# Three of four sample tiles meet every expert of a PEER layer, block by block, instead of gathering their own

## The chip, the cores and the metric

The kernel is written for one core of one Trainium2 chip, with its engines programmed one by one: TensorE (PE) multiplies matrices into PSUM, VectorE (DVE), ScalarE (ACT) and GpSimd (POOL) work elementwise, SyncE (SP) issues most of the loads. POOL also issues the indirect DMAs, in which each of 128 partitions reads its own row of a table. Each engine runs its own instructions strictly in the order written, and semaphores tie the engines together. All data are f32. The metric is the device time of one execution in microseconds (us).

## The reference

Two layers, each over a prompt of 128 tokens (one tile of 128) and a sample of 512 tokens (four tiles). A layer mixes tokens (attention and a long convolution) and then retrieves experts, which is where the change lies:

```
q = (xt @ wq).reshape(T, P_HEADS, 2, KEY_HALF)
s = einsum('thpk,hpnk->thpn', q, sub_keys)          # 8 heads x 2 x 128 scores a token
s1, i1 = top_k(s[:, :, 0], 16); s2, i2 = top_k(s[:, :, 1], 16)
cand = s1[..., :, None] + s2[..., None, :];  cidx = i1 * 128 + i2
top, pos = top_k(cand, 16);  idx = take(cidx, pos);  g = softmax(top)
u = take(u_tab, idx)                                 # 128 experts a token, rows of 1024
a = gelu(einsum('td,thkd->thk', x, u))
out = einsum('thk,thkd->td', a * g, take(v_tab, idx))
```

A layer has 16384 experts (128 x 128 keys). Each token picks 128 of them: 8 heads with 16 each. An expert is one row of u and one of v, 1024 numbers each.

## The kernel before, in words

Tile 0 is the prompt, tiles 1 to 4 are the sample. The work is cut into steps, and a list of letters (`phases`) says in which order every engine takes them. D is the dense work of the group at hand, P the dense work of the next layer's prompt, E a unit of tile 0's experts, V one of the sample's experts, R0 to R4 the routing of a tile (the choice of its experts, on DVE, L1951 to L1956 above all).

A layer runs so. The sample's dense work (D) goes beside the experts of tile 0 (E). For these, POOL gathers u rows and v rows apart, each as 128 half rows of 4 KB (L2215), into four buffers; DVE takes the dot product of each u row with its token (L1972) and adds each v row, weighted, to a sum (L1997). Then come the queries (L1089) and scores (L1099), first for tile 1 alone, then for tiles 2 to 4, for which the query weights are loaded a second time. From each 128 scores DVE picks the best 16 (L1838 to L1850); there are 16 such lists a tile.

The sample's experts (V) begin once tile 1's first heads are routed. POOL gathers whole rows of 8 KB a partition (u and v together, 1 MB a gather, L2229), 512 gathers a layer, into eight buffers. DVE takes the dot products, ACT turns each into a weight on the diagonal of a 128x128 matrix (L1438, L1442, L1459), and PE multiplies this diagonal matrix by the v rows and adds them up in PSUM (L1152). POOL reuses a buffer after PE has read it. Beside this lie the queries of tiles 2 to 4, all further routing and, in the first layer, P and the routing of tile 0 for the second layer.

SP's loads of dense weights go through a ring of three places of 1 MB. One load follows another in SP's order, and each waits for its place.

The functions below touch this. `spread` lays E beside D, `dense_first` moves dense steps ahead in PE's order alone.

Of the kernel before, what the change touches and what calls it, by code (L numbers as in the profile page):

```python
# [67 lines left out]
class Group:  # L68


    def __init__(self, name):
# [8 lines left out]
        self.parts = [(0, 1), (1, 4)] if self.latent else [(0, 1)]  # L80
        self.ny = 2 if self.latent else self.nt
        if self.latent:
# [34 lines left out]
    def totals(self):  # L117
# [45 lines left out]
def weight_loads():  # L163
# [62 lines left out]
def by_vector(layer, m):  # L226

    beside_queries = 5 * TOKEN <= m < (5 + NHP) * TOKEN
    return 1 if (beside_queries or layer < DEPTH - 1 and m >= HALVES) and m % TOKEN == TOKEN - 1 else 0


def expert_slots():


    used, pe_n, dve_n, out, before, last = [0] * NB, 0, 0, {}, {}, {}

    def take(key, b):
        used[b] += 1
        if b in last:
            before[key] = last[b]  # L240
        last[b] = key

    for layer in range(DEPTH):
        for n in range(SLOTS):
            before["p", layer, n] = last[n % QUAD] if n % QUAD in last else None
            last[n % QUAD] = ("p", layer, n)
            dve_n += 1
            out["p", layer, n] = (n % QUAD, layer * QUADS + n // QUAD + 1, "acc", dve_n)
        for m in range(STEPS_S):
            own = HALF - by_vector(layer, m)  # L250
            for i in range(HALF):
                b = m % GROUPS * HALF + i
                take(("s", layer, m * HALF + i), b)
                pe_n += i < own
                dve_n += i >= own
                out["s", layer, m * HALF + i] = (b, used[b], "v_pe", pe_n) if i < own else (b, used[b], "acc", dve_n)
    return out, before


SLOT, OCCUPIED = expert_slots()  # L260


def of_tile(layer, t, who):

    return [n for n in range((t - 1) * SLOTS, t * SLOTS) if SLOT["s", layer, n][2] == who]


# [2099 lines left out]
```

## Time and profile before

| what | value |
|---|---|
| median of three runs | 4765.94 us (4765.48 to 4771.3) |
| profiled execution, first to last instruction | 4768.1 us, 2.2 us over the median of the runs |
| PE busy | 3755.3 us (79%) |
| DVE busy | 3240.7 us (68%) |
| POOL, ACT busy | 2123.6 us (45%), 1557.8 us (33%) |
| DMA | 1604.72 MB, of them 1395.89 MB by the software queue of the gathers |
| the chain that ended last | PE 32%, DMA 30%, DVE 24% |

The span of the profile stands for the time: the page shows nothing around it. The two V stretches take 1477 us (1228 to 2705) and 1327 us (3429 to 4756). Shares of the whole span say little here, since the stages differ: the prompt's dense work (up to 480), the sample's dense work beside E (480 to 1167 and 2705 to 3371), and V.

### The profile page before, as it was taken

How to read it: one execution, taken by the hardware profiler on the slowest of the kernel's cores; microseconds unless marked ns; L12 is line 12 of the kernel's file. 1: busy time of each engine (PE TensorE's matmuls, PEld its weight loads, DVE VectorE, ACT ScalarE, POOL GpSimd, SP SyncE). 2: the span in 40 equal slices, each digit the busy share in tenths (PEclk: the TensorE clock that was granted, in tenths of full speed). 3: DMA queues.
4: the chain of work that ended last, by engine and by line, in shares of the span. 5: the costliest groups of instructions: out<-in, count | busy, mean ns of one | idle time of the engine just before them, and what ended most of it. 6: DMA issues, size and time to landing. Idle time of an engine off the chain costs nothing.

```text
span 4768.1 us, 42016 instructions
## 1 busy us (share of the span) xinstructions
PE 3755.3 (79%) x12514; PEld 2012.6 (42%) x12514; DVE 3240.7 (68%) x7387; ACT 1557.8 (33%) x4510; POOL 2123.6 (45%) x1771
## 2 busy tenths in 40 slices
PE   7988789796797766767877689989599677777776
PEld 4547465445453232423533256446454233222222
DVE  1323688768798976666567768867789866755554
ACT  2311341001234434434333333100234444444443
POOL 2330265464344434455344356546244444444443
PEclk8989899898899888888988899999799999999999
DMA  7655487676799989999999778867599999999998
GB/s 273 208 209 216 161 278 283 255 284 240 318 416 406 386 338 404 413 410 388 395 419 419 292 257 278 335 211 291 232 381 411 402 406 419 413 416 421 422 421 337
DMA packets 268415, 1604.72 MB, mean 337 GB/s; under 512 B 31686, under 2 KB 34034, under 8 KB 112540
## 3 DMA queue, kind: packets, MB, share of 16 engines
q0 software_dynamic: 234880, 1395.89, 74.0%
q1 hardware_dynamic: 33308, 206.16, 11.2%
q8 instruction: 100, 1.64, 0.1%
q14 instruction: 127, 1.04, 0.1%
HBM read 1590.62 MB, written 11.30 MB: 336 GB/s over the span
## 4 chain that ended last, share of the span: by engine, by line
PE 32%; DMA 30%; DVE 24%; issue 6%; ACT 5%; POOL 4%; SPq 0%; DVEq 0%; ACTq 0%; POOLq 0%
DMA sb_arena<-in_peer_uv,sb_idx 15%; PE ps L1152 11%; DMA sb_gbufs<-in_peer_uv,sb_idx 11%; PE ps L1048 7%; DVE sb_gbufs L1972 5%; DVE sb_arena L1972 3%; DVE sb_eacc L1997 3%; PE ps L1089 2%; PE ps L756 2%; POOL sb_gbufs L2215 2%; PE ps L729 1%; DMA sb_ring<-in_w_oab 1%; ACT sb_small L1438 1%; DVE sb_arena L1954 1%; DVE sb_arena L1956 1%
## 5 line engine op out<-in xcount | busy, mean ns | idle before, releaser
L1152 PE MATMUL ps<-sb_gbufs,sb_dge 128*128 128x512 f32 x1792 | 901.7, 652 | 290.8 <-ACT sb_dge L1459 286.5
L1152 PE MATMUL ps<-sb_arena,sb_dge 128*128 128x512 f32 x1792 | 874.6, 637 | 258.7 <-ACT sb_dge L1459 258.7
L2229 POOL DMA_INDIRECT sb_gbufs<-in_peer_uv,sb_idx x512 | 626.3, 1223 | 907.1 <-PE ps L1152 734.1
L2229 POOL DMA_INDIRECT sb_arena<-in_peer_uv,sb_idx x512 | 618.9, 1209 | 740.6 <-PE ps L1152 616.7
L1972 DVE CUSTOM_DVE_ANT_0 sb_gbufs<-sb_gbufs,sb_keep 128x1024 f32<-128x1024 f32 x512 | 625.2, 1233 | 375.7 <-DMA sb_gbufs<-in_peer_uv,sb_idx 374.3
L1972 DVE CUSTOM_DVE_ANT_0 sb_arena<-sb_arena,sb_keep 128x1024 f32<-128x1024 f32 x512 | 621.9, 1229 | 330.5 <-DMA sb_arena<-in_peer_uv,sb_idx 328.8
L1152 PEld LDWEIGHTS ps<-sb_gbufs,sb_dge 128*128 128x128 f32 x1792 | 356.2, 208 | 797.8 <-ACT sb_dge L1459 406.7
L1152 PEld LDWEIGHTS ps<-sb_arena,sb_dge 128*128 128x128 f32 x1792 | 348.5, 202 | 752.4 <-ACT sb_dge L1459 377.0
L1435 ACT ACTIVATE sb_small<-sb_small 128x2 f32<-128x2 f32 x512 | 104.1, 203 | 1515.1 <-DVE sb_small L1972 1512.8
L2215 POOL DMA_INDIRECT sb_gbufs<-in_peer_uv,sb_idx x256 | 340.6, 1330 | 322.4 <-DVE sb_small L1972 144.7
L2215 POOL DMA_INDIRECT sb_gbufs<-in_peer_uv,sb_idx_v x256 | 334.8, 1308 | 236.5 <-DVE sb_eacc L1997 168.7
L1997 DVE SCALAR_TENSOR_TENSOR sb_eacc<-sb_gbufs,sb_small,sb_eacc 128x1024 f32<-128x1024 f32 x315 | 411.2, 1306 | 27.0 <-DMA sb_gbufs<-in_peer_uv,sb_idx_v 11.6
L1442 ACT ACTIVATE sb_small<-sb_small 128x1 f32<-128x1 f32 x1024 | 340.5, 379 | 49.1 <-ACT sb_small L1438 1.5
L1438 ACT ACTIVATE sb_small<-sb_small 128x1 f32<-128x1 f32 x1024 | 340.3, 379 | 17.2
L1459 ACT ACTIVATE sb_dge<-sb_ident,sb_small 128x128 f32<-128x128 f32 x896 | 317.9, 395 | 16.6
L1972 DVE CUSTOM_DVE_ANT_0 sb_gbufs<-sb_gbufs,sb_h2p 128x1024 f32<-128x1024 f32 x256 | 312.9, 1257 | 7.5 <-DMA sb_gbufs<-in_peer_uv,sb_idx 7.2
L1089 PE MATMUL ps<-sb_hT,sb_ring 128*128 128x128 f32 (+1 forms) x1536 | 309.5, 359 | 6.6 <-DMA sb_ring<-in_w_wq 4.9
L1048 PE MATMUL ps<-sb_hT,sb_ring 128*128 128x128 f32 (+1 forms) x1152 | 264.1, 388 | 26.2 <-DMA sb_ring<-in_w_gb 14.6
L1089 PEld LDWEIGHTS ps<-sb_hT,sb_ring 128*128 128x128 f32 x1536 | 232.8, 205 | 90.6 <-issue 29.1
L1048 PEld LDWEIGHTS ps<-sb_hT,sb_ring 128*128 128x128 f32 x1152 | 165.4, 197 | 127.6 <-issue 120.9
L899 PE MATMUL ps<-sb_hT,sb_ring 128*128 128x128 f32 (+1 forms) x768 | 218.8, 444 | 0.0
L899 PEld LDWEIGHTS ps<-sb_hT,sb_ring 128*128 128x128 f32 x768 | 123.6, 199 | 104.9 <-issue 104.1
(278 smaller groups left out, 4317.2 us busy)
## 6 DMA issues: line engine op xcount, KB each, us to landing
sb_ring<-in_w_wq SPq DMA_DIRECT2D x48, 1024.0 KB, 7.6
sb_keep<-in_w_ada POOLq DMA_DIRECT2D x52, 512.0 KB, 6.1
sb_ring<-in_w_hy SPq DMA_DIRECT2D x24, 1024.0 KB, 8.1
sb_ring<-in_w_oab SPq DMA_DIRECT2D x18, 1024.0 KB, 7.8
sb_ring<-in_w_ga SPq DMA_DIRECT2D x16, 1024.0 KB, 8.1
sb_ring<-in_w_gb SPq DMA_DIRECT2D x16, 1024.0 KB, 8.1
sb_ring<-in_w_out SPq DMA_DIRECT2D x14, 1024.0 KB, 7.9
sb_gbufs<-in_peer_uv,sb_idx POOLq DMA_INDIRECT x768, 10.7
```

The costliest lines, as they stand in the source:

```text
L899: m = pe.matmul(ps[:, b, 0:T], w[:, k, c * 128:c * 128 + 128], v.hT[:, k, 0:T], start=(k == 0), stop=(k == 7))
L1048: m = pe.matmul(ps[:, b, 0:T], lhs, rhs, start=(k == ks[0]), stop=(k == ks[-1]))
L1089: m = pe.matmul(ps[:, b, 0:w1 - w0], w[:, k, (i % 2) * 128:(i % 2) * 128 + 128], v.hT[:, k, w0:w1], start=(k == 0), stop=(k == 7))
L1152: q = pe.matmul(ps[:, c, :], dge[:, b, :], gbuf[b][:, D + c * 512:D + c * 512 + 512], start=(h == 0 and i == 0), stop=(h == HALVES - 1 and ...
L1435: act.activation(dcube[:, q:q + 2], dots[:, q:q + 2], ACT.Square, scale=GELU_A ** 0.5 / GELU_C).then_inc(Z["sq"], 1)
L1438: act.activation(dth[:, i:i + 1], dots[:, i:i + 1], ACT.Tanh, scale=dcube[:, i:i + 1], bias=dots[:, i:i + 1]).then_inc(Z["th_e"], 1)
L1442: act.activation(dw[:, i:i + 1], dth[:, i:i + 1], ACT.Identity, scale=dgate[:, i:i + 1], bias=dgate[:, i:i + 1]).then_inc(Z["w_ready"], 1)
L1459: act.activation(dge[:, q + i, :], ident[:, :], ACT.Copy, scale=dw[:, q + i:q + i + 1]).then_inc(Z["diag"], 1)
L1972: dve.tensor_tensor_reduce(gbuf[b][:, 0:D], gbuf[b][:, 0:D], h2, GELU_C if group == "s" else 1.0, 0.0, ALU.mult, ALU.add, dots[:, q:q + 1] ...
L1997: m = dve.scalar_tensor_tensor(out=eacc, in0=gbuf[b][:, D:2 * D], scalar=dw[:, q:q + 1], in1=eacc, op0=ALU.mult, op1=ALU.add)
L2215: nc.gpsimd.indirect_dma_start(out=gbuf[b][:, c0:c0 + D], out_offset=None, in_=halves, in_offset=bass.IndirectOffsetOnAxis(ap=(idx_v if va ...
L2229: nc.gpsimd.indirect_dma_start(out=gbuf[b], out_offset=None, in_=I["peer_uv"], in_offset=bass.IndirectOffsetOnAxis(ap=idx[:, n + SLOTS:n + ...
```

## The change

Tile 1 is gathered as tile 0 was, in half rows, by the same quads of four (steps Q). Tiles 2 to 4 gather nothing. All 16384 experts of the layer are streamed instead, in 128 blocks of 128 experts (steps B), where block b holds the experts with second key b. Of each block SP loads u (512 KB, from `peer_ut`, a transposed copy among the inputs) and v (512 KB: 128 rows of 4 KB out of `peer_uv`, one from every 128th row of that table). PE multiplies u by the 384 tokens (8 matmuls of 384 columns), ACT and DVE work out the GELU, POOL multiplies by the gates, and PE multiplies the result by v (6 matmuls of 512 columns), summing in six PSUM banks over all blocks. PE is two blocks ahead with u.

The gates are a dense matrix, 384 tokens by 16384 experts, zero but for the chosen. Before the blocks, after routing, each token's 128 choices are split into first key, second key and weight, transposed (step T), and written as two 128x128 matrices of one-hots, whose product is the token's 128x128 gates (step G, four tokens each: 8 `tensor_scalar` on DVE and POOL, 4 matmuls, a copy by ACT). ACT's queue stores 16 tokens at a time, 1 MB, to DRAM, through two buffers. SP loads the gates back in 16 chunks a layer, one for every 8 blocks, each 1.5 MB in pieces of 512 bytes.

The queries are made for all four tiles at once. The order is then: D with E, as before; queries of four tiles; a window with the routing R1 to R4 and T and G, and P in the first layer; the blocks, with Q laid over the first 94% of them and R0 in the first layer.

```diff
-        order += ["G"] + ["D"] * 4 + ["V", "R1"] + ["D"] * 4 + ["V", "V", "R1"] + ...
+        out.append(("z", layer, order + window(layer) + dense_experts(layer)))
...
+def window(layer):
+    route = [[(f"R{t}", 5.5)] * PIECES for t in range(1, TILES)]
+    base = route[0] + route[1]
+    for t in WHOLE:
+        base += [(f"T{t}", 2.0)]
+        gates = [(f"G{t}", 1.4)] * TURNS
+        if t < WHOLE[-1]:
+            for k in range(TURNS):
+                base.append(gates[k])
+                if k % (TURNS // PIECES) == 1:
+                    base.append(route[t][k // (TURNS // PIECES)])
+        else:
+            base += gates
+    return merged(base, [("P", len(GR[0].pace()), 0.0, 0.95)]) if layer + 1 < DEPTH else ...
+def dense_experts(layer):
+    base = [("B", 1.0)] * (BLOCKS + LAG)
+    others = [("Q", UNITS * (QUADS + 1), 0.01, 0.94)]
...
@@ block.sync @@
+                for i in range(BLOCKS):
+                    if i + 2 < BLOCKS:
+                        u_load(layer, i + 2)
+                    v_load(layer, i)
+                    if i % GCHUNK == 4 and i + 4 < BLOCKS:
+                        g_load(layer, i // GCHUNK + 1)
...
@@ block.tensor, blocks @@
+                        claim(i % 2, Z["b_dve"], 2 * n + 2)
+                        pe.wait_ge(*u_arrived(layer, i))
+                        for k in range(KD):
+                            m = pe.matmul(ps[:, i % 2, 0:NW], u_block[i % UVBUFS][:, k, :], h2T[:, k, :], ...)
+                    if i >= LAG:
+                        j = i - LAG
+                        pe.wait_ge(Z["b_a"], BLOCKS * layer + j + 1)
+                        pe.wait_ge(*v_arrived(layer, j))
+                        for w in range(len(WHOLE)):
+                            for c in (0, 1):
+                                m = pe.matmul(ps[:, 2 + 2 * w + c, :], a_block[j % ABUFS][:, w * 128:w * 128 + 128], v_block[...], ...)
...
@@ block.scalar, blocks @@
+                        act.activation(buf, ps[:, i % 2, 0:NW], ACT.Square, scale=GELU_A ** 0.5)
+                        act.activation(buf, buf, ACT.Tanh, scale=GELU_C)
@@ block.vector, blocks, twice a block @@
+                        dve.scalar_tensor_tensor(out=buf, in0=buf, scalar=1.0, in1=ps[:, i % 2, 0:NW], op0=ALU.add, op1=ALU.mult)
@@ block.gpsimd, blocks @@
+                        if j % GCHUNK == 0:
+                            pool.wait_ge(Z["tg"], 16 * (BLOCKS // GCHUNK * layer + c + 1))
+                        pool.wait_ge(Z["b_dve"], 2 * n + 2)
+                        pool.tensor_tensor(split[0], split[1], g_chunk[...], ALU.mult)
```

On PE, around the middle of the first layer's experts, rows of 6 matmuls onto gathered v rows (`sb_gbufs`, `sb_arena`, times the diagonals in `sb_dge`) stood between the dense steps of the next prompt before:

```order
561 L1152 MATMUL ps<-sb_gbufs,sb_dge 128x512 x6
562 L794 MATMUL ps<-sb_ring,sb_arena 128x384 x6
563 L1152 MATMUL ps<-sb_arena,sb_dge 128x512 x6
564 L804 MATMUL ps<-sb_ident,sb_arena 96x128 x8
565 L825 MATMUL ps<-sb_arena,sb_ring 64x128 x16
566 L1152 MATMUL ps<-sb_gbufs,sb_dge 128x512 x6
```

Now, at the start of the blocks, PE has nothing dense between them (`sb_keep` holds the tokens, `sb_arena` u and v, `sb_dge` and `sb_hT` the gated results; L1210 is the last of the gate products, L1223 the product with u, L1233 that with v):

```order
628 L1145 MATMUL ps<-sb_arena 128x128
629 L1210 MATMUL ps<-sb_arena,sb_dge 128x128 x44
630 L1223 MATMUL ps<-sb_keep,sb_arena 128x384 x24
631 L1233 MATMUL ps<-sb_arena,sb_dge 128x512 x6
632 L1223 MATMUL ps<-sb_keep,sb_arena 128x384 x8
633 L1233 MATMUL ps<-sb_arena,sb_dge 128x512 x6
```

The next prompt's dense steps have moved ahead of row 630, among routing and gate products.

On DVE, the experts of the sample in the first layer, before: dot products (ISA rows, L1972) of gathered rows with one small product for each two and a dense or value row now and then:

```order
2655 L1972 ISA sb_gbufs,sb_small<-sb_gbufs,sb_keep 128x1024
2657 L1972 ISA sb_gbufs,sb_small<-sb_gbufs,sb_keep 128x1024
2659 L2073 TENSOR_TENSOR sb_small<-sb_small,sb_gwt 128x2
2660 L1997 SCALAR_TENSOR_TENSOR sb_eacc<-sb_arena,sb_small,sb_eacc 128x1024
```

Now, in the blocks: L2055 ends the GELU of the block before, L2059 begins that of this block, and between them stand tile 1's dots (L2091) and sums (L2115):

```order
1731 L2115 SCALAR_TENSOR_TENSOR sb_eacc<-sb_gbufs,sb_small,sb_eacc 128x1024
1732 L2055 SCALAR_TENSOR_TENSOR sb_hT<-sb_hT,ps 128x384
1733 L2059 SCALAR_TENSOR_TENSOR sb_hT<-sb_hT,ps 128x384
1734 L2115 SCALAR_TENSOR_TENSOR sb_eacc<-sb_gbufs,sb_small,sb_eacc 128x1024 x2
1735 L2055 SCALAR_TENSOR_TENSOR sb_hT<-sb_hT,ps 128x384
1736 L2059 SCALAR_TENSOR_TENSOR sb_hT<-sb_hT,ps 128x384
1737 L2115 SCALAR_TENSOR_TENSOR sb_eacc<-sb_gbufs,sb_small,sb_eacc 128x1024
1738 L2091 ISA sb_gbufs,sb_small<-sb_gbufs,sb_keep 128x1024
```

Two DVE rows on PSUM a block are new on this path, and about two rows of gathered work stand behind them.

On SP, before, the second layer's first loads (qc, kvc) stood right behind the query weights (wq) of the prompt:

```order
45 L656 DMA sb_arena<-in_keysT 128x2048
46 L661 DMA sb_ring<-in_w_wq 128x2048 x8
47 L661 DMA sb_ring<-in_w_qc 128x3072
48 L661 DMA sb_ring<-in_w_kvc 128x2304
```

Now the whole stream of blocks stands between them, u and v by turns, with the gates in the same queue:

```order
113 L711 DMA sb_ring<-in_w_wq 128x2048 x8
114 L622 DMA sb_arena<-in_peer_ut 128x1024 x2
115 L636 DMA sb_arena<-gates 128x24x128
116 L622 DMA sb_arena<-in_peer_ut 128x1024
117 L628 DMA sb_arena<-in_peer_uv 128x1024
118 L622 DMA sb_arena<-in_peer_ut 128x1024
119 L628 DMA sb_arena<-in_peer_uv 128x1024
```

A load of gates (L636) is followed in its queue by the u and v of the blocks behind it.

## Rows read from the trace of the kernel before

**Rows 1.** The page: span, busy time, clock, DMA share and rate by slices.
```profile
span 4768.1 us, 42016 instructions
PE 3755.3 (79%) x12514; PEld 2012.6 (42%) x12514; DVE 3240.7 (68%) x7387; ACT 1557.8 (33%) x4510; POOL 2123.6 (45%) x1771
...
DMA  7655487676799989999999778867599999999998
```

**Rows 2.** Busy time by stretch: two V stretches, part of one, the first prompt pass.
```profile
core 0: us, PE busy (x) PEld busy (x) DVE busy (x) ACT busy (x) POOL busy (x), PEclk, DMA share, GB/s
1228.00:2705.00 1477.00, 1106.81 (x3176) 558.54 (x3175) 1089.54 (x2607) 584.97 (x1822) 648.53 (x526) 0.89 0.96 392
3429.00:4756.00 1327.00, 1037.85 (x2393) 443.77 (x2393) 887.54 (x2196) 573.22 (x1795) 600.64 (x504) 0.96 0.99 406
4300.00:4600.00 300.00, 224.19 (x477) 87.27 (x475) 162.88 (x318) 134.08 (x421) 137.08 (x120) 0.98 1.01 422
55.00:480.00 425.00, 363.73 (x2130) 235.43 (x2122) 126.99 (x351) 102.56 (x258) 110.82 (x147) 0.87 0.60 213
```

**Rows 3.** Chain of waits, 4300 to 4400: start, length, what.
```profile
4352.59 12.47 DMA sb_arena<-in_peer_uv,sb_idx
4365.09 1.23 DVE sb_arena L1972
4368.50 3.71 PE ps L1152 x8
```

**Rows 4.** PE's timeline at the borders of the expert stages: start, length, instruction.
```profile
1167.39 3.84 PE L1089 MATMUL ps<-sb_hT,sb_ring 128*128 128x128 f32 x32 [0.90 <-ACT sb_hT L1376]
...
2703.40 1.98 PE L1152 MATMUL ps<-sb_arena,sb_dge 128*128 128x512 f32 x4 [0.46 <-ACT sb_dge L1459]
...
3371.44 3.84 PE L1089 MATMUL ps<-sb_hT,sb_ring 128*128 128x128 f32 x32 [0.79 <-ACT sb_hT L1376]
```

**Rows 5.** PE's timeline, 1448 to 1460: 16 matmuls of 384 columns, 12 of 512.
```profile
1448.24 5.32 PE L1089 MATMUL ps<-sb_hT,sb_ring 128*128 128x384 f32 x16
1453.40 0.83 PE L1099 MATMUL ps<-sb_arena 128*128 128x128 f32 x6
1454.07 5.32 PE L1152 MATMUL ps<-sb_arena,sb_dge 128*128 128x512 f32 x12
1459.22 0.83 PE L1099 MATMUL ps<-sb_arena 128*128 128x128 f32 x6
```

**Rows 6.** DVE groups by shape: busy us, mean ns, idle before.
```profile
L1838 DVE MAX8 sb_arena<-ps 128x8 f32<-128x128 f32 x160 | 41.1, 290 | 36.9 <-PE ps L1099 36.1
L1841 DVE MATCH_REPLACE8 sb_arena<-sb_arena,ps 128x128 f32<-128x128 f32 x160 | 44.0, 281 | 0.0
L1841 DVE MATCH_VALUE_LOAD sb_arena<-sb_arena,ps 128x8 f32 x160 | 14.0, 88 | 3.3
L1776 DVE SCALAR_TENSOR_TENSOR sb_arena<-ps,sb_arena 128x512 f32<-128x512 f32 x8 | 5.5, 685 | 0.0
L1776 DVE SCALAR_TENSOR_TENSOR sb_arena<-ps,sb_arena 128x128 f32<-128x128 f32 x8 | 2.3, 284 | 0.0
L1866 DVE TENSOR_SCALAR sb_arena<-sb_arena 128x128 f32<-128x128 f32 x8 | 2.0, 252 | 0.3
L1972 DVE CUSTOM_DVE_ANT_0 sb_gbufs<-sb_gbufs,sb_h2p 128x1024 f32<-128x1024 f32 x256 | 312.9, 1257 | 7.5 <-DMA sb_gbufs<-in_peer_uv,sb_idx 7.2
L1997 DVE SCALAR_TENSOR_TENSOR sb_eacc<-sb_gbufs,sb_small,sb_eacc 128x1024 f32<-128x1024 f32 x315 | 411.2, 1306 | 27.0 <-DMA sb_gbufs<-in_peer_uv,sb_idx_v 11.6 <-DVE sb_eacc L1997 0.5 <-issue 0.3
```

**Rows 7.** DVE groups, 1465 to 2705, in which four tiles are routed.
```profile
L1954 DVE TENSOR_TENSOR sb_arena<-sb_arena 128x800 f32<-128x800 f32 x32 | 30.3, 989 | 0.6
L1951 DVE TENSOR_TENSOR sb_arena<-sb_arena,sb_iota 128x800 f32<-128x800 f32 x32 | 30.2, 985 | 0.0
L1956 DVE TENSOR_REDUCE sb_arena<-sb_arena 128x32 f32<-128x1600 f32 x16 | 29.1, 1820 | 0.6
L1895 DVE FIND_INDEX8 sb_arena<-sb_arena 128x8 uint32<-128x50 f32 x32 | 5.8, 203 | 0.0
L1889 DVE MAX8 sb_arena<-sb_arena 128x8 f32<-128x50 f32 x32 | 3.9, 196 | 0.0
```

**Rows 8.** POOL groups by shape.
```profile
L2215 POOL DMA_INDIRECT sb_gbufs<-in_peer_uv,sb_idx x256 | 340.6, 1330 | 322.4 <-DVE sb_small L1972 144.7 <-DVE sb_gwt L1909 97.1 <-issue 63.0
L2149 POOL TENSOR_TENSOR sb_arena<-sb_arena 128x512 f32<-128x512 f32 x16 | 29.4, 1835 | 87.6 <-DVE sb_arena L1798 87.5
L2149 POOL TENSOR_TENSOR sb_arena<-sb_arena 128x128 f32<-128x128 f32 x16 | 7.7, 482 | 61.9 <-DVE sb_arena L1798 61.8
```

**Rows 9.** DMA queues, 845 to 865: packets, MB, share of 16 engines.
```profile
q0 software_dynamic: 1356, 4.94, 61.6%
q1 hardware_dynamic: 474, 3.37, 40.3%
```

**Rows 10.** DMA queues, 1976 to 1986; q1 carries pieces of 512 bytes.
```profile
q0 software_dynamic: 522, 3.83, 93.0%
q1 hardware_dynamic: 519, 0.26, 9.1%
```

**Rows 11.** Stores and loads by source, whole run: KB each, us to landing.
```profile
spectra<-sb_gbufs POOLq DMA_DIRECT2D x8, 1024.0 KB, 5.2
sb_arena<-spectra SPq DMA_DIRECT2D x8, 1024.0 KB, 12.9
out_y<-sb_x SPq DMA_DIRECT2D x5, 512.0 KB, 7.8
```

More of the change, by code:

```diff
@@ L223 @@
 TURN_OF = {n: i for i, n in enumerate(TURN)}
[L226 to L265, printed above, removed]
 def spread(pace, first, steps, end):
@@ L553, in meet, with follow @@
             eng.wait_ge(Z["arrived"], 4 * k)
[L555 removed]
+        def follow(eng, dense, quads, route, turned, gates_of, blocks, finished, spectra, modulation):
             for k, (kind, layer, order) in enumerate(PHASES):
@@ L1159, in route, with quads @@
-            def route(tile, layer):
-                for _ in range(PH // PAIR_HEADS - len(INLINE) if tile == 1 else PIECES):
-                    yield
-            def first_gathers(layer):
-                yield
-            follow(pe, dense, expert_step, route, first_gathers, spectra, modulation, ahead=True)
+            def quads(tile, layer):
+                for _ in range(UNITS * (QUADS + 1)):
+                    yield
+            def route(tile, layer):
+                for _ in range(PIECES):
+                    yield
@@ new lines, in finished, with turned @@
+            def finished(tile):
+                yield
+            def turned(t, layer):
+                n = len(WHOLE) * layer + t - WHOLE[0]
+                pe.wait_ge(Z["split"], n + 1)
+                claim(0, Z["idT"], n + 1)
+                for i, part in enumerate((routing_s["row"], routing_s["column"], routing_s["gex"].rearrange("p h k -> p (h k)"))):
+                    m = pe.transpose(ps[:, 0, i * 128:i * 128 + 128], part, ident[:, :])
+                m.then_inc(Z["tid"], 1)
+                yield
@@ L1168, in _ @@
+            follow(pe, dense, quads, route, turned, gates_of, blocks, finished, spectra, modulation)
         @block.scalar
@@ new lines, in quads @@
+            def quads(tile, layer):
+                k0 = (2 * layer + tile) * QUADS
+                for m in range(QUADS):
+                    q = QUAD * (m % 2)
+                    for _ in range(UNITS - 1):
+                        yield
+                    act.wait_ge(Z["inner"], k0 + m + 1)
+                    act.activation(dth[:, q:q + QUAD], din[:, q:q + QUAD], ACT.Tanh, scale=GELU_C).then_inc(Z["th_p"], 1)
+                    yield
+                for _ in range(UNITS):
+                    yield
@@ L1492, in _ @@
+            follow(act, dense, quads, route, turned, gates_of, blocks, finished, spectra, modulation)
         @block.vector
@@ L2284, in _ @@
                 ada_load(n)
-            follow(pool, dense, expert_step, route, first_gathers, spectra, modulation)
+            follow(pool, dense, quads, route, turned, gates_of, blocks, finished, spectra, modulation)
 EVEN_ODD = np.concatenate([np.arange(0, DEC_SEQ, 2), np.arange(1, DEC_SEQ, 2)])
```

803 lines of the change are left out of this document (410 added, 393 removed).

## The prediction

> **What bounds the kernel now.** I read the busy time by slices first, then the stretches of the two expert stages, then the chain of waits in one of them. The slices show DMA at nine tenths or more through both V stages and at five to eight tenths elsewhere, with PE busy all along [rows 1]. The stretches say the same in numbers: in the late part of layer 1's V stage the DMA engines are full (1.01) at 422 GB/s while PE is busy 224 of 300 us and DVE 163; over the whole stages the share is 0.96 and 0.99 [rows 2]. The chain shows the mechanism: a gather of 1 MB takes 12.47 us, then come the dot (1.23) and the multiplication (3.71), and only then is the buffer free for the next gather [rows 3]. So V is bound by the bytes that it gathers, 512 MB a layer. PE runs at 2.4 GHz nearly throughout (granted 0.98 of full) [rows 2], though busy only three quarters.
>
> The two stages to compare run from the first query matmul to the last instruction of the experts: 1167.4 to 2705.4 is 1538 us in layer 0, and 3371.4 to the end, 4768.1, is 1397 us in layer 1 [rows 1, 4]. Everything outside them is the same in both kernels (the dense work with E beside it); I count it at zero. The sums are made against the span, 4768.1, which lies 2.2 us above the median of the runs.
>
> **The change part by part.**
>
> *Queries of four tiles, then nothing beside them.* A list of 16 takes DVE five passes of about 288 ns and three value loads of about 83: 290 + 290 + 281 + 290 + 287 + 250 = 1.69 us (the rows of L1838 and L1841 stand for all) [rows 6]. Four tiles of 16 lists are 64 x 1.69 = 108 us. PE needs less: 16 x 8 x 0.429 = 55 us, and 64 small scores. With the way in, 116 us a layer. Before, most of this lay beside gathers and cost nothing.
>
> *Routing.* Four tiles in 1465 to 2705 cost DVE 30.3 + 30.2 + 29.1 us in the three large groups, thus 22.4 a tile; the small ones (two of some twenty shown) bring it to 38 us by my sum of their rows, and 42 with the gaps of dependent instructions [rows 7]. R1 and R2 stand alone at the window's head, 84 us.
>
> *Gate products.* A one-hot is a tensor_scalar of 128 columns, 0.25 us on DVE [rows 6]. For tiles 2 and 3 DVE makes four a turn and POOL four; four turns and a piece of routing (5.25) are 16 x 0.25 + 5.25 + gaps = 9.6 us, eight times a tile: 77, and 154 for both. POOL has no such row; from its 482 ns for two inputs of 128 columns down to DVE's 252 [rows 6, 8]. Even at 482 ns it needs 7.7 us in these 9.6, so it hides behind DVE; I take the upper end. For tile 4 DVE makes six a turn, 1.5 us. There the store decides: a buffer of 16 tokens is filled for four turns and must land before it is refilled; a 1 MB store landed in 5.2 us, a 1 MB load in 12.9 [rows 11]. With 7.6 us between them, nearer to the store, (4 x 1.5 + 7.6) / 8 = 1.7 a turn: 32 turns, 55 us. Three transposes with their copies: 12. The window is 84 + 154 + 55 + 12 = 305 us in layer 1.
>
> In layer 0 the prompt's dense work P is laid over it. In the first pass that work, with modulations and filters in it, kept DVE busy 127 us and PE 364 of 425 us [rows 2]. Its 16 lists alone are 27 us of DVE. I take the middle, 76 us, added to DVE's path, and 60 us for some 85 handovers between engines in a common order, under 1 us each; ends are 30 and 250 (the latter if the prompt takes its 425 again beside only a third of the routing). Layer 0's window: 305 + 76 + 60, about 440 us; 380 to 560.
>
> *The blocks.* PE: 16 matmuls of 384 columns took 5.16 us from start to next start, 0.322 each; 12 of 512 columns 5.15, 0.429 each [rows 5]. A block is 8 x 0.322 + 6 x 0.429 = 5.15 us, and weight loads hide as they did there.
>
> DMA: a packet of 4 KB cost 163 ns (61.6% of 320 us over 4.94 MB / 4096 = 1206 packets; q1's 8 KB packets 314 there) [rows 9]. A piece of 512 bytes cost 28 ns (9.1% of 160 us over 519) [rows 10]. A block with its share of tile 1's gathers, for the 122 blocks that have any: (256 + 269) packets of 4 KB and 384 of 512 bytes, so (525 x 163 + 384 x 28) / 16 = 6.0 us. So DMA still bounds the stage, though it moves 294 MB instead of 537.
>
> DVE: two passes over 384 columns of PSUM, between 284 (128 columns) and 685 ns (512), so 0.55 each, and 2.17 units of quads at 1.3 with the small ones: 1.1 + 2.9 + 0.2 = 4.2 us [rows 6]. POOL: 2.17 gathers at 1.33 and a product of 384 columns, 0.48 to 1.84, say 1.4: 4.3 us [rows 8]. ACT needs about 1. None of these binds alone.
>
> What adds to 6.0 is the order of loads. In 1976 to 1986 the two queues passed 522 and 519 packets: one for one, whatever the size [rows 10]. A load of gates is 192 pieces an engine, and up to 64 gathered packets an engine are in flight: 192 x 0.028 + 64 x 0.163 = 16 us until the u behind it is begun, and 5 more until it has landed beside gathers. PE needs it 2.5 blocks, 15 us, after its issue. So each of 15 chunks makes PE about 5 us late, of which I count 4, 0.5 a block: 6.5 us. Stage: 122 x 6.5 + 6 x 5.15 = 824 us, and 20 more at its head, when the first chunk can only be loaded after the last store has landed (7.6 + 12.9 [rows 11]) and POOL, which waits for it, holds back the gathers behind it. 845 us; the floor is 122 x 6.0 + 31 + 20 = 783.
>
> A rule of the Trainium skill speaks against the v loads. They take rows with a pitch of 128 x 8 KB = 1 MB. No row here has such a pitch. The page DMA: Bandwidth & Descriptors, section Latency and other measured facts, gives 207 GB/s at a pitch of 512 KiB and 164 at 2 MiB where a padded tile has 214. By it the v packets would cost 3 to 30% more, an estimate of 5 to 50 us a layer, which would put the time at 4540 to 4630.
>
> *Ends.* Layer 0: three sums of two passes, 8 us. Layer 1: 8, three final norms, one store (7.8 [rows 11]), 21 us. SP's first loads of layer 1's sample dense work now stand behind the stream; they need 10 us and are issued as the last v is read, so they lie beside the last block and the sums. If that cover fails, 10 us.
>
> *Sum.* Layer 0: 116 + 440 + 845 + 8 = 1409, 129 less than 1538. Layer 1: 116 + 305 + 845 + 21 = 1287, 110 less than 1397. 4768 - 239 = 4529; I say **4530**.
>
> **Rivals.**
> 1. *Chunks of gates block u (slower).* For: the two queues go one for one [rows 10]. If the gathers are refilled during a chunk, its 192 pieces each wait for a packet of 4 KB: 192 x 0.191 + 5 = 42 us, 27 late instead of 4. Over 30 chunks that is 690 us more: 5220. Against: POOL refills only as DVE goes on, and DVE waits for the block. It turns the sign from 8 us more a chunk than I count. 0.13.
> 2. *The pitch of the v rows bites.* Were a v packet twice 163 ns: 16384 x 0.163 / 16 = 167 us a layer, 4860. Half of that, 4700. For: 128 rows at one power of two. Against: packets of 4 KB cost 163 ns from random rows of the same table [rows 9]. 0.10.
> 3. *The window is longer.* Turns at 1.5 times my price, through waits between PE, ACT and DVE, and P at its upper end: 100 a layer and 110 more: about 4740. For: PE was idle between small steps in the first pass [rows 2]. 0.12.
> 4. *All overlaps well.* Blocks at 6.0, window 380: 4530 - 122 - 60 = 4350. For: V reached 1.01 of DMA [rows 2]. 0.10.
> 5. *The change doesn't free PE's clock:* if PE idles in the blocks and is granted half its clock, a block costs 10.3 us, 460 a layer more: 5450. Against: 0.98 granted at 75% busy [rows 2], and here 80%. 0.02.
>
> **How the numbers follow.** Forecast, with 4370 to 4690 as its own range, 0.53. The range 4350 to 4800 leaves out most of rivals 1 and 5, and the upper half of 2: two in ten with the tail below. Within 0.2% (9.5 us, what a measurement of this kernel can tell from none) is 0.02: no case ends there but by chance. Slower: rivals 1 and 5 and half of 2: 0.20. Faster: 0.78.
>
> **What would show it.** Right: in the blocks a DMA share above 0.9, 4 KB packets near 163 ns, PE 78% busy at full clock, u and v by turns every 6.5 us; DVE waiting for gathers or PSUM, not for POOL. Right for the window: DVE nearly full, one-hots at 0.25. Wrong: waits of PE for in_peer_ut of more than 10 us after each load of gates (rival 1); q1 packets of 4 KB well above 163 (rival 2); POOL's one-hots over 0.6 us, or the window above 560 (rival 3). The forecast falls if the two block stages together take more than 1930 us.

## The result, and the profile after

The kernel after takes 5690.12 us (median of 4 runs, 5686.25 to 5697.39), the kernel before 4768.62 on the same chip (4765.48 to 4780.3): 1.1927 times as long, with an interval of 1.1908 to 1.1945. It is slower by 19%, where 5% faster was predicted, and lies far outside the range. The profiled execution has a span of 5684.4 us.

The page of the kernel after; the first line to be set against [rows 1]:

```profile
span 5684.4 us, 49488 instructions
PE 4948.7 (87%) x17140; PEld 2882.7 (51%) x17140; DVE 2922.8 (51%) x7040; ACT 938.2 (17%) x1790; POOL 2212.6 (39%) x2155
...
PE   7887897985575899999999889898368999999998
PEclk8988998987787999999999999999669999999999
DMA  7644776812233677667666477772025666767772
DMA packets 371860, 1152.26 MB, mean 203 GB/s; under 512 B 32583, under 2 KB 133363, under 8 KB 342941
```

Before, the nines stood in the row of the DMA engines [rows 1]. Now they stand in PE's row, with the granted clock at nine tenths or more under them (1.00 in the rows below), and DMA has mostly sixes and sevens there. The busy time by stretch (columns as in [rows 2]) says it stage by stage: queries, window and blocks of layer 0, then of layer 1.

```profile
1170.00:1294.00 124.00, 123.98 (x381) 62.77 (x382) 80.05 (x457) 12.32 (x18) 0.00 (x0) 1.00 0.14 47
1294.00:1890.00 596.00, 352.67 (x1949) 307.44 (x1948) 352.15 (x1238) 148.78 (x231) 225.56 (x342) 0.77 0.29 109
1890.00:3215.00 1325.00, 1321.11 (x3584) 681.30 (x3582) 491.55 (x882) 137.52 (x290) 462.47 (x384) 1.00 0.67 224
3890.00:4014.00 124.00, 124.00 (x382) 62.77 (x383) 72.39 (x451) 12.20 (x17) 0.00 (x0) 1.00 0.12 43
4014.00:4337.00 323.00, 156.22 (x782) 136.05 (x781) 274.15 (x965) 101.62 (x102) 213.60 (x320) 0.64 0.19 80
4337.00:5660.00 1323.00, 1319.15 (x3585) 680.62 (x3584) 464.24 (x804) 139.57 (x293) 460.47 (x384) 1.00 0.66 223
```

In both block stages PE is busy all the time (1321 of 1325 us, 1319 of 1323). The forecast set against these rows:

| | forecast, L0 / L1 | measured, L0 / L1 | more |
|---|---|---|---|
| queries | 116 / 116 | 124 / 124 | 16 |
| window | 440 / 305 | 596 / 323 | 174 |
| blocks | 845 / 845 | 1325 / 1323 | 958 |

Together 1148 us, of the 1154 between 4530 and the span. Five sixths are the blocks. PE's timeline in layer 1's blocks (start, length, instruction), to be set against [rows 5]:

```profile
4603.97 5.31 PE L1233 MATMUL ps<-sb_arena,sb_dge 128*128 128x512 f32 x12
4609.12 5.32 PE L1223 MATMUL ps<-sb_keep,sb_arena 128*128 128x384 f32 x16
4614.28 5.31 PE L1233 MATMUL ps<-sb_arena,sb_dge 128*128 128x512 f32 x12
4619.43 5.32 PE L1223 MATMUL ps<-sb_keep,sb_arena 128*128 128x384 f32 x16
```

The program issues 8 products with u and 6 with v a block; the trace has 16 and 12 rows of its own for them, called records here. One f32 matmul stands in the trace as two records. The durations per record are those of [rows 5], 0.322 and 0.429 us from start to start, so a block is 16 x 0.322 + 12 x 0.429 = 10.3 us of PE. 128 of them are about 1320, and that is the stage. The page's groups count the same:

```profile
L1223 PE MATMUL ps<-sb_keep,sb_arena 128*128 128x384 f32 x4096 | 1364.3, 487 | 7.7 <-DMA sb_arena<-in_peer_ut 7.7
L1233 PE MATMUL ps<-sb_arena,sb_dge 128*128 128x512 f32 x1536 | 680.1, 592 | 0.0
L1233 PE MATMUL ps<-sb_arena,sb_hT 128*128 128x512 f32 x1536 | 679.7, 592 | 0.0
```

2 layers x 128 blocks x 8 are 2048 matmuls with u, and 4096 records. The first line also says what PE waited for: 7.7 us for u in the whole run. (The mean length of 487 ns is longer than the 322 from start to start, so a record overlaps the next; the distance of the starts is the one to reckon with.)

It could have been read before. The page of the kernel before has the diagonals that ACT makes and the matmuls that use them:

```profile
L1152 PE MATMUL ps<-sb_gbufs,sb_dge 128*128 128x512 f32 x1792 | 901.7, 652 | 290.8 <-ACT sb_dge L1459 286.5
L1152 PE MATMUL ps<-sb_arena,sb_dge 128*128 128x512 f32 x1792 | 874.6, 637 | 258.7 <-ACT sb_dge L1459 258.7
...
L1459 ACT ACTIVATE sb_dge<-sb_ident,sb_small 128x128 f32<-128x128 f32 x896 | 317.9, 395 | 16.6
```

896 diagonals, each used for two halves of 512 columns, are 1792 matmuls; L1152 has 3584 records. The order of instructions under The change also has L1152 in rows of x6, in another part of the stage than the x12 of [rows 5]; by itself that would only be a hint.

### The profile page after: what moved, and what is told of

Same layout as the page of the kernel before. It is cut to its first block, busy times and chain, and to the rows that moved or that the text cites. A ratio compares the mean times of both kernels' runs of the same rounds, so it can differ in the third digit from the quotient of the medians.

```text
span 5684.4 us, 49488 instructions
## 1 busy us (share of the span) xinstructions
PE 4948.7 (87%) x17140; PEld 2882.7 (51%) x17140; DVE 2922.8 (51%) x7040; ACT 938.2 (17%) x1790; POOL 2212.6 (39%) x2155
## 4 chain that ended last, share of the span: by engine, by line
PE 72%; DVE 11%; POOL 7%; DMA 4%; issue 4%; ACT 2%; SPq 0%; DVEq 0%; ACTq 0%; POOLq 0%
PE ps L1233 23%; PE ps L1223 23%; PE ps L1097 6%; POOL sb_dge L2314 5%; PE ps L1135 5%; PE ps L1210 3%; PE ps L805 2%; DVE sb_eacc L2115 1%; PE ps L778 1%; DVE sb_gbufs L2091 1%; PE ps L1115 1%; DMA sb_gbufs<-in_peer_uv,sb_idx_u 1%; PE ps L948 1%; POOL sb_gbufs L2277 1%; PE ps L874 1%
## 5 line engine op out<-in xcount | busy, mean ns | idle before, releaser
L1223 PE MATMUL ps<-sb_keep,sb_arena 128*128 128x384 f32 x4096 | 1364.3, 487 | 7.7 <-DMA sb_arena<-in_peer_ut 7.7
L2277 POOL DMA_INDIRECT sb_gbufs<-in_peer_uv,sb_idx_v x512 | 694.0, 1356 | 1017.2 <-DVE sb_eacc L2115 894.1
L1223 PEld LDWEIGHTS ps<-sb_keep,sb_arena 128*128 128x128 f32 x4096 | 778.7, 190 | 604.8 <-issue 119.0
L2277 POOL DMA_INDIRECT sb_gbufs<-in_peer_uv,sb_idx_u x512 | 639.0, 1248 | 1006.1 <-DVE sb_small L2091 785.4
L2059 DVE SCALAR_TENSOR_TENSOR sb_hT<-sb_hT,ps 128x384 f32<-128x384 f32 x256 | 141.7, 554 | 1637.8 <-ACT sb_hT L1560 1637.8
L1233 PE MATMUL ps<-sb_arena,sb_dge 128*128 128x512 f32 x1536 | 680.1, 592 | 0.0
L1233 PE MATMUL ps<-sb_arena,sb_hT 128*128 128x512 f32 x1536 | 679.7, 592 | 0.0
L2115 DVE SCALAR_TENSOR_TENSOR sb_eacc<-sb_gbufs,sb_small,sb_eacc 128x1024 f32<-128x1024 f32 x508 | 658.1, 1295 | 36.8 <-DMA sb_gbufs<-in_peer_uv,sb_idx_v 6.9
L2314 POOL TENSOR_SCALAR sb_dge<-sb_iota,sb_arena 128x128 f32<-128x128 f32 x640 | 418.0, 669 | 637.4 <-ACT sb_arena L1526 521.9
L1210 PE MATMUL ps<-sb_arena,sb_dge 128*128 128x128 f32 x1536 | 308.3, 369 | 250.2 <-POOL sb_dge L2314 137.8
L1233 PEld LDWEIGHTS ps<-sb_arena,sb_hT 128*128 128x128 f32 x1536 | 291.9, 190 | 340.9 <-issue 308.0
L1233 PEld LDWEIGHTS ps<-sb_arena,sb_dge 128*128 128x128 f32 x1536 | 291.9, 190 | 340.0 <-issue 306.1
L1210 PEld LDWEIGHTS ps<-sb_arena,sb_dge 128*128 128x128 f32 x1536 | 272.4, 269 | 291.8 <-POOL sb_dge L2314 192.6
L2091 DVE CUSTOM_DVE_ANT_0 sb_gbufs<-sb_gbufs,sb_h2p 128x1024 f32<-128x1024 f32 x256 | 317.3, 1273 | 8.6 <-DMA sb_gbufs<-in_peer_uv,sb_idx_u 8.1
L2091 DVE CUSTOM_DVE_ANT_0 sb_gbufs<-sb_gbufs,sb_keep 128x1024 f32<-128x1024 f32 x256 | 303.9, 1218 | 0.0
L2045 DVE TENSOR_SCALAR sb_arena<-sb_iota,sb_arena 128x128 f32<-128x128 f32 x768 | 232.3, 367 | 58.1 <-PE ps L1210 49.4
```

What stands on the lines that cost most here:

```text
L1210: m = pe.matmul(ps[:, n % 2, u * 128:u * 128 + 128], rows_of[n % 2][:, u, :], columns_of[n % 2][:, u, :], start=True, stop=True)
L1223: m = pe.matmul(ps[:, i % 2, 0:NW], u_block[i % UVBUFS][:, k, :], h2T[:, k, :], start=(k == 0), stop=(k == 7))
L1233: m = pe.matmul(ps[:, 2 + 2 * w + c, :], a_block[j % ABUFS][:, w * 128:w * 128 + 128], v_block[j % UVBUFS][:, c * 512:c * 512 + 512], star ...
L2045: m = dve.tensor_scalar(columns_of[n % 2][:, u, :], iota[:, :], column[:, k:k + 1], weight[:, k:k + 1], ALU.is_equal, ALU.mult)
L2059: dve.scalar_tensor_tensor(out=buf, in0=buf, scalar=1.0, in1=ps[:, i % 2, 0:NW], op0=ALU.add, op1=ALU.mult).then_inc(Z["b_dve"], 1)
L2091: dve.tensor_tensor_reduce(gbuf[b][:, 0:D], gbuf[b][:, 0:D], h2, 1.0, 0.0, ALU.mult, ALU.add, dots[:, q:q + 1]).then_inc(Z["ttr"], 1)
```

## The experiments

**The blocks with half the matmuls.** If PE bounds the blocks, half of its work must lay bare the next bound, which the prediction had put at 845 us a stage.

```
-                        for k in range(KD):
+                        for k in range(0, KD, 2):
...
-                            for c in (0, 1):
+                            for c in ((0, 1) if j in (0, BLOCKS - 1) else (0,)):
```

> The changed kernel with half of PE's work in the blocks: u meets the tokens in 4 of 8 matmuls, v in 3 of 6 (the first and the last block keep 6); all loads, DVE, ACT and POOL stay. The output is a part sum. Theory A (an f32 matmul stands in the trace as two records, so a block costs PE 10.3 us and PE alone bounds the blocks): PE's price falls to 5.15 us, the blocks fall to the next bound, which my forecast's other terms put at 6.5 us a block, 845 us a layer instead of 1323: about 4735 us. Theory B (the blocks are held up by the loads, u, v and gates in one queue): no change, 5690. Theory C (below PE lie waits between the engines' orders, dearer than I counted): between, 5000 to 5300.

4705.29 us, 0.9841 of before (0.9819 to 0.9863). Its two block stages:

```profile
1895.00:2734.00 839.00, 711.67 (x1808) 359.25 (x1806) 553.59 (x882) 137.10 (x290) 471.22 (x384) 0.92 0.96 354
3849.00:4679.00 830.00, 704.07 (x1808) 356.97 (x1807) 530.22 (x804) 138.76 (x293) 469.79 (x384) 0.93 0.96 356
```

839 and 830 us where the forecast for the blocks was 845, with the DMA engines 0.96 busy. PE's work is now what the forecast took it for, and the sum as a whole comes out, 6 and 15 us too high; this run does not test its terms one by one. PE's two pieces and its wait for u, and that wait's sum from 2000 to 2600 (us in total, times, longest):

```profile
2200.85 4.55 PE L1223 MATMUL ps<-sb_keep,sb_arena 128*128 128x384 f32 x8 [7.43 <-DMA sb_arena<-in_peer_ut]
2205.23 2.74 PE L1233 MATMUL ps<-sb_arena,sb_dge 128*128 128x512 f32 x6
2207.81 2.74 PE L1223 MATMUL ps<-sb_keep,sb_arena 128*128 128x384 f32 x8
...
PE ps L1223 <- DMA sb_arena<-in_peer_ut: 81.8, 11, 11.3
```

In these 600 us 11 chunks of gates were loaded, and PE waited 11 times for u, 7.4 us on average and never over 11.3: the late chunks that were forecast at 5 us each, and not rival 1's 27. A wait costs more than its length: the 8 records behind it took 4.38 us to the next start, the next 8 took 2.58, and the granted clock in those 4.4 us was 0.60. The sum had no term for that.

**A quarter of the matmuls.** Does PE still weigh on the e1 kernel?

```
+                        for k in (0, 4):
...
+                        for w in (range(len(WHOLE)) if j in (0, BLOCKS - 1) else (0,)):
```

> As the run with half of PE's work, but u in 2 of 8 matmuls and v in 2 of 6 (the first and last block keep 6): PE needs 3.0 us a block. The output is a part sum. Theory A: DMA at 6.0 to 6.5 us a block bounds already at half the work, so no more than 1% below that run, about 4720. Theory C: what bounds there is PE with its waits on the chain u, ACT, DVE, POOL, v, and less of PE's work gives another 100 us or more.

4642.08 us, 0.9708 (0.9683 to 0.9734): 1.3% under e1, a little more than allowed for. So PE's work still weighed some 33 us a stage in e1. The blocks take 806 and 797 us at DMA shares of 0.98 and 0.99. The floor of the transfers is thus near 800 a stage or somewhat below; the forecast had 783.

**The pitch of the v rows.** e1, in which the DMA engines are nearly full, with v's rows taken as neighbours, 8 KB apart in place of 1 MB.

```
-                sp.dma_start(v_block[i % UVBUFS], rows_of_block[layer, i][:, D:2 * D])
+                sp.dma_start(v_block[i % UVBUFS], I["peer_uv"][layer * N_EXPERTS + i * 128:layer * N_EXPERTS + i * 128 + 128, D:2 * D])
```

> As the run with half of PE's work, but each block's 128 v rows are neighbours in the table (pitch 8 KB instead of 1 MB); they are other experts' rows, so the output is another one. Theory A: the packets cost the same 163 ns, the time is that of the run with half the work within 0.5%. Rival (the pitch of 1 MB slows the v loads; v landed in 6.9 us where u took 3.4): 2 to 5% below that run, and v lands in about 4 us.

4722.15 us, 0.9881 (0.9863 to 0.99), 0.36% more than e1. A v block landed in 7.5 us, in e1 in 7.6. The packets of q1, the queue of these loads, took 29.6% of 4718.3 us here and 29.7% of 4703.0 in e1, which is the same time. The pitch of 1 MB costs nothing here: rival 2 falls. The trace does not agree with the losses by pitch that the Trainium skill gives (DMA: Bandwidth & Descriptors, Latency and other measured facts), at least for rows of 4 KB with two queues busy beside each other; its figures are for tiles with 16 KiB a partition, and none is for 1 MiB.

**Two chunks of gates instead of sixteen.** e1 with the other loads of gates left out.

```
-                    if i % GCHUNK == 4 and i + 4 < BLOCKS:
+                    if i == 4:
...
-                        if j % GCHUNK == 0:
+                        if j % GCHUNK == 0 and c < 2:
```

> As the run with half of PE's work, but of 16 chunks of gates a layer only two are loaded, and the later blocks use them again, so the output is another one. It takes 14 x 49152 / 16 pieces of 512 bytes away, 75 us of the DMA engines a layer, and the waits behind them in SP's queue, which I put at 0.5 us a block, 60 us a layer. Theory A: 270 us below the run with half the work. If the pieces only fill holes: no change.

4479.86 us, 0.9376 (0.9357 to 0.9395): 225 under e1 where 270 were expected. Layer 0's blocks:

```profile
1897.00:2624.00 727.00, 684.40 (x1803) 345.08 (x1802) 573.03 (x882) 136.24 (x290) 485.37 (x384) 0.98 0.97 378
```

112 us less than in e1 for 14 chunks, 8 each; the forecast had 5 of packets (192 x 0.028) and 4 of lateness. PE is now 94% busy, which may be why no more came back; no run shows it.

**PE made the bound again.** Half of the products with u, all of v's: 8 x 0.322 + 12 x 0.429 = 7.7 us a block.

```
-                        for k in range(KD):
+                        for k in range(0, KD, 2):
```

> The changed kernel with u in 4 of 8 matmuls and v whole, so that PE needs 2.58 + 5.15 = 7.7 us a block; the output is a part sum. Theory A (PE alone bounds the blocks while its price is above 6.5): each block falls by 2.58 us and no more, 256 x 2.58 = 660 us: 5030, halfway to the run with half of all. If something else began to bind above 7.7 us, the time stays above 5080.

5039.0 us, 1.0563 (1.0545 to 1.058). From 2100 to 2400:

```profile
2100.00:2400.00 300.00, 300.00 (x777) 147.68 (x776) 153.38 (x294) 41.35 (x88) 151.07 (x124) 1.00 0.90 312
```

PE is busy all of it. From the kernel after (10.3 us a block) to this one (7.7) the time fell by 651 us, 2.54 for each of 256 blocks, against the 2.58 of PE's work that was left out. From 7.7 to 5.15 (e1) it fell by only 334.

**The window, 1: the prompt earlier.** Layer 0's window took 273 us more than layer 1's, where P is not laid over it. Here P is merged in until 0.3 of the window instead of 0.95.

```
-    return merged(base, [("P", len(GR[0].pace()), 0.0, 0.95)]) ...
+    return merged(base, [("P", len(GR[0].pace()), 0.0, 0.3)]) ...
```

> The changed kernel, but in layer 0 the next prompt's dense steps P lie over the first 0.3 of the window's planned time instead of 0.95, beside the routing of tiles 1 and 2. The rest of layer 0's window is then like layer 1's. Theory H (P costs 273 us in the window since its steps and the gate turns, in one order, wait for each other, with PE at 0.77 of its clock): P beside routing alone takes about 300 us and the turns 240, 540 in all, 50 us less than 596: 5640. Theory W (P's work simply adds to the path, wherever it lies): 5690 within 10 us.

5645.35 us, 1.1834 (1.1797 to 1.1871), 45 us under the kernel after. Its window is 548 us long instead of 596 (the first piece ends about where POOL's one-hots start):

```profile
1294.00:1587.00 293.00, 194.69 (x1114) 159.07 (x1114) 143.60 (x508) 47.60 (x126) 27.13 (x30) 0.79 0.35 130
1587.00:1842.00 255.00, 164.70 (x831) 145.68 (x832) 200.66 (x704) 101.39 (x102) 208.53 (x312) 0.69 0.24 99
```

So where P lies matters, and its work does not simply add. That it is one common order of P's steps and the gate turns in which they wait for each other is argued from this, not shown apart.

**The window, 2: POOL's one-hots.** The groups of one-hots in the kernel after (L2314 and L2042 compare only, L2045 compares and multiplies), and the waits for POOL's in layer 1's window, of PE's weight loads (PEld) and of its matmuls:

```profile
L2314 POOL TENSOR_SCALAR sb_dge<-sb_iota,sb_arena 128x128 f32<-128x128 f32 x640 | 418.0, 669 | 637.4 <-ACT sb_arena L1526 521.9
L2045 DVE TENSOR_SCALAR sb_arena<-sb_iota,sb_arena 128x128 f32<-128x128 f32 x768 | 232.3, 367 | 58.1 <-PE ps L1210 49.4
...
L2042 DVE TENSOR_SCALAR sb_dge<-sb_iota,sb_arena 128x128 f32<-128x128 f32 x128 | 32.5, 294 | 10.3 <-PE ps L1210 5.0 <-ACT sb_arena L1526 4.9
```

```profile
PEld ps L1210 <- POOL sb_dge L2314: 93.4, 85, 4.9
...
PE ps L1210 <- POOL sb_dge L2314: 59.0, 52, 4.6
```

POOL takes 0.669 us for one on average (median 0.597), above the 0.482 that I had called the upper end, and PE waits for it. The transposes (L1198) on PE's timeline mark where each tile begins:

```profile
4096.03 0.90 PE L1198 MATMUL ps<-sb_ident,sb_arena 128*128 128x128 f32 x3 [81.64 <-DVEq L2026]
...
4189.68 0.85 PE L1198 MATMUL ps<-sb_ident,sb_arena 128*128 128x128 f32 x3
...
4284.10 0.67 PE L1198 MATMUL ps<-sb_ident,sb_arena 128*128 128x128 f32 x3
```

From the window's start at 4014 that is 82 us of routing, 94 for tile 2, 94 for tile 3 and 53 for tile 4, where the forecast had 84, 81, 81 and 59 (each tile with its 4 us of transposes). All of the excess lies in the two tiles for which POOL makes four a turn; from 4097 to 4284 the chain that ended last is POOL's L2314 for 85%.

In this run POOL makes one of four for tiles 2 and 3, and PE uses it for all.

```
-                    for u in range(onehots_by_pool(t)):
+                    for u in range(1 if t < WHOLE[-1] else onehots_by_pool(t)):
...
-                        m = pe.matmul(..., rows_of[n % 2][:, u, :], columns_of[n % 2][:, u, :], ...)
+                        m = pe.matmul(..., rows_of[n % 2][:, 0 if t < WHOLE[-1] else u, :], columns_of[n % 2][:, u, :], ...)
```

> The changed kernel, but for tiles 2 and 3 POOL makes one of its four one-hots a turn and PE uses it for all four tokens, so the gates are not the reference's. Theory P (POOL's one-hots, 0.67 us each where I took 0.48, pace the turns of tiles 2 and 3; they stand for 49% of the chain in layer 1's window and 21% in layer 0's): a turn of tiles 2 and 3 falls to DVE's 2.4 us or less with a routing piece in four: layer 1's window 323 to about 290, layer 0's 596 to about 550: 5610. Rival (the handovers between DVE, PE and ACT pace them, POOL just comes last): under 20 us in all.

5617.54 us, 1.1761 (1.1725 to 1.1797), 73 under the kernel after: 47 in layer 0's window, as expected, and 21 in layer 1's, where 33 were. There the turns took 216 us instead of 237; 384 of POOL's 640 one-hots were left out. What PE waits for in these turns is now DVE's one-hots (77.9 us in all), no longer POOL's (2.8): the next bound lies close by.

**One record a matmul.** If the second record is the price of f32, bf16 must bring the blocks to their transfers with nothing left out. ACT narrows u and v (two copies a block); tokens and weights are bf16 too, so the products are rounded.

```
+                act.activation(u16[i % 2], u_block[i % UVBUFS], ACT.Copy).then_inc(Z["u16"], 1)
+                act.activation(v16[i % 2], v_block[i % UVBUFS], ACT.Copy).then_inc(Z["v16"], 1)
...
-  m = pe.matmul(ps[:, i % 2, 0:NW], u_block[i % UVBUFS][:, k, :], h2T[:, k, :], ...)
+  m = pe.matmul(ps[:, i % 2, 0:NW], u16[i % 2][:, k, :], h2T[:, k, :], ...)
```

> The changed kernel with the blocks' products in bf16: ACT narrows each block's u and v (two passes of 1024 columns, about 2.1 us a block), the tokens are stored in bf16, POOL writes its product in bf16, PE sums in f32 PSUM; routing, gates and tile 1 stay f32. Theory A (the f32 matmul of the blocks is two records of 0.322 or 0.429 us, and that alone made them 10.3 us): a bf16 matmul is one record of half that length or less, PE needs 2.6 to 5.2 us a block, DMA bounds as in the run with a quarter of PE's work: 4640 to 4710, below the kernel before by 1 to 3%. Rival: ACT, with 3.1 us a block and waits on both loads in its order, becomes the bound: above 4800.

4678.8 us, 0.98 (0.9771 to 0.9828), within the 4640 to 4710 expected. Its group and a piece of its timeline:

```profile
L1227 PE MATMUL ps<-sb_keep,sb_ring 128*128 128x384 bf16 x2048 | 459.4, 377 | 750.1 <-ACT sb_ring L1558 749.8
...
4212.65 1.46 PE L1227 MATMUL ps<-sb_keep,sb_ring 128*128 128x384 bf16 x8 [0.20 <-ACT sb_ring L1558]
4213.94 0.38 PE L1237 MATMUL ps<-sb_ring,sb_hT 128*128 128x512 bf16 x1
```

2048 records for 2048 matmuls, and each is shorter too: 8 of them take 1.29 us to the next start, 0.16 each, at a granted clock of 1.00, so such a matmul costs a quarter of its f32 form (0.64). The block stages are 822 and 820 us at a DMA share of 0.97. The blocks as planned, with all bytes and all products, take what was forecast for them (845) once PE's work falls under the transfers'. The 750 us that PE waits for ACT are waits for the narrowing (L1558); ACT is busy 379 of 822 us and is not full. Whether the kernel before would gain by bf16 too was not run.

**Gates stored by chunk.** b1, with gates laid so that a load takes runs of 12 KB, and the 24 stores of a layer runs of 512 bytes.

```
-        gates = nc.dram_tensor("gates", [DEPTH, STAGINGS, 128, BLOCKS * STAGED], f32).ap()
+        gates = nc.dram_tensor("gates", [DEPTH, BLOCKS // GCHUNK, 128, STAGINGS, GCHUNK * STAGED], f32).ap()
...
+                sp.dma_start(g_chunk[c % 2], gates[layer, c]).then_inc(Z["tg"], 16)
...
```

> As the bf16 run, and the gates lie in DRAM by chunk, so that a load reads 12 KB a partition in one run, while a store writes 16 runs of 512 bytes a partition into the window, where DMA is at 0.2 to 0.3. If pieces of 512 bytes cost what the run with two chunks showed (226 us for 28 of 32 chunks), nearly the same comes back: the chunk's bytes still take 14 x 1.5 MB / 418 GB/s = 50 us a layer of the 75. 4500 to 4580. If the stores of 512 byte runs hold the window up, its layer 1 length rises above 340 us and the gain is halved.

4526.09 us, 0.9485 (0.9456 to 0.9513), 153 under b1. The turns in layer 1's window took 242 us from the first transposes to the last gate product (3506.8 to 3748.5), in the kernel after 241, so the stores with short pieces hold nothing up. From 2000 to 2600 the share is 1.02 at 407 GB/s; in b1 it was 0.98 at 362. In the same 600 us ACT, which takes u from the load here, waited for it (b1, then b2):

```profile
ACT sb_ring L1558 <- DMA sb_arena<-in_peer_ut: 116.1, 11, 15.6
ACT sb_ring L1557 <- DMA sb_arena<-in_peer_ut: 10.9, 3, 5.0
```

Eleven waits for eleven chunks became three short ones for thirteen. The bytes must still be carried: q1's packets cost 0.163 us in b2 (53.5% of 16 x 600 us over 31595), and 24 of 4 KB an engine are 3.9 us a chunk where 192 pieces were 5.4 (by [rows 10]). That is 1.5 us of the 4.8 a chunk that came back; the rest goes with the waits behind the chunks, which are nearly gone.

**All of it**: b2 with P early, as in w1.

> The bf16 run with the gates stored by chunk, and the prompt's dense steps in the first 0.3 of layer 0's window. If the 45 us of the run with the prompt first come back whole beside blocks that DMA bounds: 4480. If the prompt's loads or the stores of gates get in each other's way in the shorter window: 4500 or more.

4485.61 us, 0.9408 (0.9391 to 0.9425), 40 under b2: faster than both kernels. Its blocks:

```profile
1844.00:2584.00 740.00, 430.85 (x1792) 179.95 (x1789) 571.13 (x882) 379.85 (x544) 462.74 (x384) 0.87 1.00 397
3721.00:4452.00 731.00, 445.21 (x1769) 184.39 (x1767) 545.00 (x800) 375.80 (x540) 426.52 (x379) 0.84 0.99 395
```

The DMA engines are full again, as in V before [rows 2], with 294 MB to carry a layer instead of 537. The blocks multiply in bf16, and the time is to be compared with the f32 kernels with that in mind.

## Why the prediction was wrong, point by point

- **PE's term is the step that failed**: "A block is 8 x 0.322 + 6 x 0.429 = 5.15 us". The durations were right, and were durations of records; I took the 16 and 12 records of [rows 5], which the caption there calls matmuls, for 16 and 12 matmuls. They are 8 and 6. With 10.3 in place of 5.15, PE and not DMA bounds the block: 128 x 10.3 = 1320, measured 1325 and 1323. The counts of the groups show the two records, e5 that PE still sets the time at 7.7 us a block, e1 that at 5.15 it hardly does, and b1 that the f32 form is what costs.
- **"So DMA still bounds the stage"** followed from it, and fell with it. The stage's sum without PE's error held as a whole: 845 forecast, 839 and 830 in e1.
- **Gate chunks**: 4 us of lateness and 5 of packets forecast, 8 in all by e4. The 7.4 us of waiting in e1 are no further term: part of them is the time in which the chunk's own pieces are carried. In the kernel after the chunks are hidden: PE waits for u 7.7 us in all. Rival 1 is out.
- **Queries**: the same mistake, 55 us of PE being 110. PE is busy all of the 124 us, DVE 80 and 72, so PE sets them. DVE's 108 was too high: in layer 1 it was busy 72 us for 56 of the 64 lists, 1.3 us a list where I had 1.69 by adding up mean lengths, and records on DVE overlap too (in [rows 6] L1838 is busy 41.1 us for 160 records of 0.290). The remaining lists fall into the window.
- **Layer 1's window**: 323 against 305. That POOL "hides behind DVE" was wrong: its work is the path in tiles 2 and 3, which came out 26 us over their terms. POOL's one-hot was priced too low (0.669 against 0.482); w2 shows it. Routing and tile 4 came out 2 and 6 us under theirs. DVE's price held: its mean length is 0.367, but in tile 4 four of L2045 and two of L2042 start again every 1.51 us, against the 1.5 of the sum. The 1.7 a turn that the store was to set there is met too (53 us for 32 turns with the transposes), though not by the store: from 4284 to 4337 PE's gate products are 71% of the chain.
- **Layer 0's window**: 596 against 440, above my 560. P added 136 us in the sum and 273 in the kernel. Its 76 us of DVE held (DVE is busy 352 us here, 274 in layer 1's window), but PE is busy 196 us more (353 and 156), and the sum gave PE's share of P no term. 48 us go with P put early, 47 with POOL's one-hots; no run shows whether the two add up. Of the 225 us that w1's window still has over layer 1's, 203 lie ahead of the first transposes (285 us against 82), where P runs beside the routing of R1 and R2, and 21 in tile 2. PE's clock, granted at 0.77 in this window and 0.64 in layer 1's, takes part where PE is on the path; no run tells how much.
- **Rival 3** came true in part: the windows are 174 us longer together, and both its signs are met, POOL's one-hots over 0.6 us and a window above 560. Alone it would have given about 4700, inside the range. Nothing near rival 4's 4350 was reached.
- **Rival 5's number** (10.3 us a block, 5450) is nearest to the result by luck and not by its reason: it wanted half a clock, and the clock was 1.00 with PE never idle.
- **My own sign of failure**, block stages over 1930 us together, is met with 2648.

## What to carry to other kernels

Before a duration per record is multiplied by a number of instructions of the program, count records against instructions on one line whose number is known: here 3584 against 1792. Where a change moves work from the DMA engines to TensorE, work out both per unit in the type that the matmul has; in f32 the dense form lost by 19%, in bf16 the same plan gained 2% on the f32 kernel before, and with long runs in the gate loads and the prompt placed early, 6%. Price an instruction by the distance of starts and not by its mean length, on DVE as on PE. And an engine without a row for an operation has no upper end from a different operation: POOL's one-hot cost 1.4 times what I took as one.

## What the runs showed of the hardware

- An f32 matmul of 384 columns is two records of 0.322 us from start to start at a granted clock of 1.00, 0.64 together; in bf16 it is one of 0.16 (b1).
- After a wait of 7.43 us PE took 4.38 us for 8 records that took 2.58 right behind, with 0.60 of the clock granted (e1).
- A tensor_scalar of 128 x 128 f32 that compares takes 0.669 us on POOL on average, from 0.590 to 1.407, and 0.294 on DVE; one that compares and multiplies takes 0.367 on DVE, with starts 0.27 apart in a row of four.
- 128 rows of 4 KB at a pitch of 1 MB landed as fast as at 8 KB (7.6 and 7.5 us).
- Gates loaded in runs of 12 KB instead of 512 bytes gave back 153 us over 32 loads (b2 against b1; the stores changed with them). The packets' own time falls by 32 x 1.5 = 48 us, an estimate from [rows 10] and b2's q1; the rest goes with the waits for the u behind a chunk, 116 us in 600 before and 11 after.
